# Attention in a hybrid encoder layer: value product ahead of the score in each half step, value weights first in the front stage, and the output stage's barrier ahead of the last stores' landing

## The chip, the cores and the metric

The kernel runs on all 8 cores of one Trainium2 chip. Each core computes one batch element on its own; nothing is exchanged. A core has TensorE (matmuls), VectorE, ScalarE, GpSimd, and SyncE, which here issues most DMAs. The metric is the time on the device in microseconds of the slowest of the eight cores; lower is better.

## What is computed

One layer of an encoder over 4096 tokens of width 1024, per batch element. An RMS norm and one input projection feed three branches: A, softmax attention with 8 query heads and 2 key/value heads of 128 channels; B, a gated delta rule in both directions, in chunks of 64 tokens; M, cross attention to 256 memory tokens. Their results are gated by silu(z), projected back, normalised and added to x.

```python
h = rms_norm(x, norm_pre_w)
aq, ak, av, bqkv, ba, bb, mq, z = split(h @ w_in)
aq = rope(rms_norm(aq, q_norm_w)); ak = rope(rms_norm(ak, k_norm_w))
y_a = softmax(aq @ ak.T * 128 ** -0.5) @ av          # 8 heads, 2 kv heads
q, k, v = split(silu(centred_conv(bqkv)))
y_b = rms_norm(delta_rule(l2(q), l2(k), v, g, beta)   # forward
               + flip(delta_rule(flip(...))))         # backward
y_m = softmax(mq @ mk.T * 128 ** -0.5) @ mv          # memory tokens
mix = concat(y_a, y_b, y_m) * silu(z)
x = x + rms_norm(mix @ w_out, norm_post_w)
```

## The kernel before, in words

The program of a core has four stages, each closed by a barrier of all engines: front (`stage_front`), projections, convolution, gates and memory attention (`stage_proj`), attention and delta rule (`stage_main`), output (`stage_out`). Every engine's program is written out by hand, with semaphores between them; each engine runs its own in order. On TensorE a wait is an instruction of its own ahead of the matmul.

**Front.** It works on tiles of 128 tokens (32 of them, NT) and blocks of 512 (8, NB). SyncE loads the x tiles and six pieces of 256 columns of `w_in` (`load_wq`). ScalarE takes the sum of squares of a tile (`stats`), VectorE scales it (`normal`), TensorE transposes it (`turn`), and ScalarE or VectorE copies the result into `hT` (`evac`). There are five projection steps u per block (four pairs of query heads, one of keys); each is followed by `sums` (sums of squares), by VectorE's four rotary products into `ra`, GpSimd's subtract and add, and a scaling. From the second step of a block on TensorE also makes one tile of values (`values`). GpSimd casts each weight piece into `wq` (`cast`), and the value and gate weights into `wv`; in the kernel before it does the latter after its first rotary step. SyncE's load of x tile t waits until VectorE has scaled the tile whose buffer it takes.

**Attention and delta rule.** Attention goes in 86 blocks of up to three query tiles, each over 32 key tiles, that is in 2752 half steps hh. TensorE makes the score of half step hh (one matmul of 384 columns, line 1718) four half steps ahead of its use, ScalarE the exponential (line 1747), and TensorE the value products of it (three matmuls of 129 columns, line 1734). There are four score banks in PSUM, so the score of hh + 4 waits, like the value product of hh, for the exponential of hh (semaphore `a_p`). Between the half steps pieces of the delta rule are laid by the list below: seven per chunk of 64 tokens, with 64 chunks (each step takes one of either direction). b1 to b4 are bursts of small matmuls on 64x64 parts of the array (line 1261 and others), z2, z3 and z4 are four matmuls of 128 columns each. Bursts are spread evenly, about ten half steps apart; z4 lies 0.3 of the way from b1 to b2, z2 0.6 of the way from b3 to b4, z3 0.6 of the way from b4 to the next b1.

```python
UNITS = ("b1", "z4", "b2", "b3", "z2", "b4", "z3")
WITHIN = {"z4": 0.3, "z2": 0.6, "z3": 0.6}
```

**Output.** 32 tiles of 128 tokens: TensorE transposes the mixed rows (line 1862), VectorE gates them, TensorE projects them (line 1878). In the kernel before SyncE waits, as its last act in `stage_main`, for all stores of y to have landed (semaphores `d_y` and `y_out`), and joins the barrier after that.

Of the kernel before, what the change touches and what calls it, by code (L numbers as in the profile page):

```python
# [126 lines left out]
def stage_front(c, hT, wst, wbf):  # L127
# [4 lines left out]
    with contextlib.ExitStack() as st:  # L132
# [19 lines left out]
        vst = [T("vst%d" % i, [128, 256], BF16) for i in range(2)]  # L152
        f_par, f_wg = c.sem("f_par"), c.sem("f_wg")
# [3 lines left out]
        f_wl = [S("f_wl%d" % i) for i in range(4)]  # L157
# [4 lines left out]
        q_out, v_out = c.q_out, [S("v_out0"), S("v_out1")]  # L162
# [11 lines left out]
        def sp_program():  # L174
# [20 lines left out]
            def store_v(t):  # L195
                sp.wait_ge(f_vc, t + 1)
                sp.dma_start(out=c.v_s[t * 128:(t + 1) * 128, :], in_=vst[t % 2][:]).then_inc(v_out[t % 2], 16)

            def load_wq(i, need=0):
# [3 lines left out]
                sp.dma_start(out=wst[w][:, :, c0:c0 + 256], in_=w_in_v[:, :, src:src + 256]).then_inc(f_wl[i % 4], 16)  # L203
# [13 lines left out]
            load_wq(3)  # L217
            load_wq(4, 2)
            load_x(6)
            load_wq(5, 4)  # L220
# [13 lines left out]
            for i in range(2):  # L234
                sp.wait_ge(v_out[i], 16 * (NT // 2))

        def pool_program():
            pool.dma_start(out=npre[:, :, 0], in_=c.npre_d).then_inc(f_par, 16)
            pool.dma_start(out=nw[:], in_=c.qkw_d).then_inc(f_par, 16)
            pool.dma_start(out=wgf, in_=w_in_v[:, :, 3072:3088]).then_inc(f_wg, 16)  # L240
            pool.wait_ge(f_par, 32)
# [10 lines left out]
            cast(0, 1, 0, 256)  # L252

# [6 lines left out]
            for u in range(NU):  # L260
                b = u % NR
                if u == 1:
                    pool.wait_ge(f_wl[3], 16)
                    cast(2, 4, 1, 0)
                if u == 2:
                    pool.wait_ge(f_wl[0], 32)
                    cast(1, 2, 0, 0)
                if u == 3:
                    pool.wait_ge(f_wl[1], 32)
# [29 lines left out]
        def pe_program():  # L299
# [28 lines left out]
            for u in range(NU):  # L328
# [14 lines left out]
                if tile_of(u) < NT:  # L343
# [12 lines left out]
        def act_program():  # L356
# [30 lines left out]
            for u in range(NU):  # L387
# [12 lines left out]
                if pr >= 1:  # L400
                    t = 4 * tb + pr - 1
                    act.wait_ge(f_val, t + 1)
                    if t >= 2:
                        act.wait_ge(v_out[t % 2], 16 * (t // 2))
# [3 lines left out]
                    act.copy(vst[t % 2][:], ps[:, 7, 0:256]).then_inc(f_vc, 1)  # L408
            root(NU - 1)

        def dve_program():
# [22 lines left out]
            normal(4)  # L434
            dve.wait_ge(f_par, 32)
            for u in range(NU):
# [14 lines left out]
                if tile_of(u) < NT:  # L451
# [1608 lines left out]
```

## Time and profile before

| what | us |
|---|---|
| median of three runs | 2493.72 |
| fastest, slowest of the three | 2491.38, 2791.33 |
| the profiled execution | 2497.62 |
| its span on the slowest core (core 5) | 2496.1 |
| spans of the other cores | 2475.1 to 2489.5 |

| stage | us from the start of the span | TensorE in it |
|---|---|---|
| front | 0 to about 266 | idle for much of the first 60 us |
| projections, convolution, gates, memory attention | about 266 to 882 | busy |
| attention and delta rule | 882.8 to 2240 | busy but for a few us |
| output | 2240.7 to 2496.1 | busy |

The engine names in the profile are PE (TensorE's matmuls), PEld (its weight loads), DVE (VectorE), ACT (ScalarE), POOL (GpSimd) and SP (SyncE); a q behind a name is the engine's instruction queue. L1718 is line 1718 of the kernel. A row of the timeline is a run of like instructions: start, length from the first's start to the last's end, engine, line, operation, and in brackets the idle time before it and what ended it. Matmuls overlap in it: a matmul's record includes its way through the array, so neighbours begin before it ends.

### The profile page before, as it was taken

Reading aid. Unit: us, or ns where it says so; the run is one execution under the profiler, and the core shown is the slowest. Engines: PE = TensorE matmul, PEld = TensorE weight load, DVE = VectorE, ACT = ScalarE, POOL = GpSimd, SP = SyncE. Lnnn points to the kernel's source line nnn. Section 1 sums busy time; section 2 is a strip of 40 time slices with the busy share of each in tenths; the row PEclk is TensorE's granted clock in tenths of the full one; section 3 lists DMA queues with packets and bytes.
Section 4 is the critical chain, followed back from the end, with each engine's and each line's share of the span. In section 5 each row is a group of like instructions: output and inputs, shape, how many; then the busy total and the mean of one; then the engine's idle time right before and its main releaser. Section 6 shows DMA issues by size and latency. Waiting matters only on the chain. (4 is left out here: it accounts for less than half of the span.)

```text
span 2496.1 us, 88198 instructions; the slowest of 8 cores (2475.1 to 2496.1 us)
## 1 busy us (share of the span) xinstructions
PE 2389.8 (96%) x31454; PEld 1610.9 (65%) x31454; DVE 1587.2 (64%) x2579; ACT 1698.8 (68%) x3984; POOL 1098.4 (44%) x1105
## 2 busy tenths in 40 slices
PE   4899899999999989999999999999999999989998
PEld 2455344564444468888888887787878888764553
DVE  3888688625777636666666666666666666644444
ACT  4687698524434378888888887888888888862221
POOL 5789754322110045555555555555555555410000
PEclk8999999999999999999999999999999999999999
DMA  7654435535112643333334333434333333329883
GB/s 228 191 155 125 125 70 93 120 81 169 66 62 68 155 79 75 86 82 75 86 75 84 76 81 77 67 74 72 72 73 74 73 75 75 100 85 313 276 269 122
DMA packets 332964, 274.84 MB, mean 110 GB/s; under 512 B 172000, under 2 KB 297968, under 8 KB 332288
## 3 DMA queue, kind: packets, MB, share of 16 engines
q1 hardware_dynamic: 320096, 222.94, 37.6%
q0 software_dynamic: 12448, 46.26, 5.6%
q8 instruction: 268, 4.39, 0.8%
q14 instruction: 152, 1.25, 0.3%
HBM read 189.02 MB, written 80.08 MB: 108 GB/s over the span
## 5 line engine op out<-in xcount | busy, mean ns | idle before, releaser
L1747 ACT ACTIVATE sb_pT<-ps 128x384 bf16<-128x384 f32 (+1 forms) x2752 | 1085.5, 527 | 211.4 <-PE ps L1718 207.5
L1734 PE MATMUL ps<-sb_arena,sb_pT 128*128 128x129 bf16 x8192 | 911.3, 220 | 3.7 <-issue 2.6
L1718 PE MATMUL ps<-sb_share,sb_arena 128*128 128x384 bf16 (+1 forms) x2752 | 895.7, 326 | 6.3 <-PEq L1085 4.7
L1734 PEld LDWEIGHTS ps<-sb_arena,sb_pT 128*128 128x128 bf16 x8192 | 690.7, 98 | 179.3 <-issue 6.3
L1718 PEld LDWEIGHTS ps<-sb_share,sb_arena 128*128 128x128 bf16 x2752 | 268.5, 98 | 33.5 <-issue 8.1
L1402 DVE COPY sb_W<-ps 128x512 f32<-128x512 f32 x192 | 132.8, 692 | 238.5 <-PE ps L1261 238.2
L878 PE MATMUL ps<-sb_hT,sb_wbf 128*128 128x512 bf16 x1024 | 237.5, 379 | 1.8 <-DVE sb_fst L1069 1.7
L1261 PE MATMUL ps<-sb_W 64*64 64x128 f32 (+1 forms) x8192 | 216.8, 242 | 5.4 <-issue 5.3
L1261 PEld LDWEIGHTS ps<-sb_W 64*64 64x64 f32 x8192 | 187.2, 134 | 27.1 <-issue 6.8
L825 PE MATMUL ps<-sb_hT,sb_wbf 128*128 128x512 bf16 x752 | 179.7, 383 | 5.2 <-DVE sb_preb L1052 5.2
L982 ACT ACTIVATE sb_sl<-ps 128x512 f32<-128x512 f32 x128 | 76.5, 598 | 157.8 <-PE ps L878 156.9
L878 PEld LDWEIGHTS ps<-sb_hT,sb_wbf 128*128 128x128 bf16 x1024 | 100.0, 98 | 123.1 <-issue 3.2
L1878 PE MATMUL ps<-sb_wo,sb_mx 128*128 128x512 bf16 x768 | 176.5, 379 | 0.0
L1605 POOL TENSOR_TENSOR sb_Sp<-sb_St,sb_EDC 128x512 f32<-128x512 f32 x126 | 129.8, 1040 | 97.4 <-DVE sb_St L1465 97.3
L1885 ACT ACTIVATE sb_junk<-ps 128x1024 bf16<-128x1024 f32 x32 | 32.8, 1025 | 193.9 <-PE ps L1878 193.9
L1069 DVE SCALAR_TENSOR_TENSOR sb_fst<-sb_sl,ps 128x512 bf16<-128x512 f32 x128 | 87.5, 685 | 117.0 <-ACT sb_sl L982 103.3
L338 PE MATMUL ps<-sb_hT,sb_wq 128*128 128x512 bf16 x640 | 149.4, 388 | 5.8 <-POOL sb_wq L246 4.8
L1574 POOL TENSOR_TENSOR sb_EA<-sb_msk,sb_BETA 128x256 f32<-128x256 f32 x64 | 39.2, 612 | 224.6 <-DVE sb_MT L1427 224.6
L1878 PEld LDWEIGHTS ps<-sb_wo,sb_mx 128*128 128x128 bf16 x768 | 73.9, 98 | 83.8 <-issue 0.7
L1611 POOL TENSOR_TENSOR sb_osq<-sb_osum 128x512 f32<-128x512 f32 x32 | 33.3, 1039 | 212.5 <-DVE sb_osum L1476 212.5
L1464 DVE TENSOR_TENSOR sb_Sb<-sb_Sp,ps 128x512 bf16<-128x512 f32 x126 | 86.6, 687 | 62.7 <-PE ps L1355 61.3
L1852 POOL DMA_DIRECT2D out<-sb_yt x32 | 17.1, 535 | 247.3 <-DVE sb_yt L1907 247.3
(236 smaller groups left out, 4142.5 us busy)
## 6 DMA issues: line engine op xcount, KB each, us to landing
sb_arena<-w_in POOLq DMA_DIRECT2D x8, 2048.0 KB, 11.4
szT_s<-sb_fst SPq DMA_DIRECT2D x128, 128.0 KB, 1.9
sb_share<-gr_s SPq DMA_DIRECT2D x128, 128.0 KB, 3.9
sb_sz<-szT_s SPq DMA_DIRECT2D x32, 512.0 KB, 9.5
out<-sb_yt POOLq DMA_DIRECT2D x32, 512.0 KB, 7.3
sb_xt<-x SPq DMA_DIRECT2D x31, 512.0 KB, 4.7
sb_BQ<-qk_s SPq DMA_DIRECT2D x84, 128.0 KB, 2.9
sb_KV<-kv_s SPq DMA_DIRECT2D x84, 128.0 KB, 3.0
```

The costliest lines, as they stand in the source:

```text
L338: i = pe.matmul(ps[:, bk(u, s), :], wq[:, kc, 2 * pr + s, :], hT[:, kc, tb * 512:(tb + 1) * 512], start=(kc == 0), stop=(kc == 7))
L825: i = pe.matmul(ps[:, s % 2, :], wbf[g % 2][:, kc, hs(cl)], hT[:, kc, tb * 512:(tb + 1) * 512], start=(kc == 0), stop=(kc == 7))
L878: i = pe.matmul(ps[:, s % 3, :], wbf[ZW[g]][:, kc, hs(cl)], hT[:, kc, tb * 512:(tb + 1) * 512], start=(kc == 0), stop=(kc == 7))
L1069: dve.scalar_tensor_tensor(out=fst[s % 4][:], in0=th[s % 4][:], scalar=1.0, in1=ps[:, s % 3, :], op0=ALU.add, op1=ALU.mult).then_inc(z_f, 1)
L1261: i = pe.matmul(XY[cols, h, slot], weights(rows, h), moving(rows, h), start=True, stop=True)
L1402: dve.tensor_copy(W[k % 2][:, :, 0:2], XY[:, :, 0:2]).then_inc(v_l[k], 1)
L1464: dve.tensor_tensor(Sb[(cc + 1) % 2][:, d], Sp[:, d], Z, ALU.add).then_inc(v_sb, 1)
L1605: pool.tensor_tensor(Sp[:, d], St[:, d], edc(cc, p), ALU.mult).then_inc(g_sp, 1)
L1718: pe.matmul(ps[:, hh % 4, 0:w * 128], kT[g][:, n * 128:(n + 1) * 128], qt[b % 2][:, 0:w * 128], start=True, stop=True).then_inc(a_s, 1)
L1734: i = pe.matmul(acc(a), pT[hh % NP][:, hs(a)], vp[g][:, kt, 0:129], start=(kt == 0 and a == 0), stop=(kt == NT - 1 and a == w - 1))
L1747: act.activation(out=pT[hh % NP][:, 0:w], in_=ps[:, hh % 4, 0:w], func=AF.Exp, scale=SCALE).then_inc(a_p, 1)
L1878: i = pe.matmul(ps[:, (t % 2) * 2 + hf, :], lhsT, wo[:, kc, hf * 512:(hf + 1) * 512], start=(kc == 0), stop=(kc == 15))
```

## The change

1. In `stage_main` TensorE makes in each half step first the three value products and then the score four half steps ahead. Before it was the other way round.
2. In `stage_front` GpSimd casts the value and gate weights right after the first two casts of query weights, before the first rotary step. The load semaphores are three instead of four, so the fourth weight piece waits for the first cast, the fifth for the second, and the sixth for the value weights. TensorE makes the transposes of tile 4 after the second projection step instead of after the first, and VectorE scales tile 4 after its first four rotary products instead of before them. The values are staged in four buffers instead of two.
3. The waits for the landing of the y stores move from the end of `stage_main` to `stage_out`, behind SyncE's loads of the second block and before its first load of y. `yq` and `yb` are placed first in the stage's memory.

```diff
@@ stage_front, SyncE
             load_wq(2)
             load_x(5)
-            load_wq(3)
-            load_wq(4, 2)
+            load_wq(3, 2)
+            load_wq(4, 4)
             load_x(6)
-            load_wq(5, 4)
+            sp.wait_ge(f_wv, 2)
+            load_wq(5)
@@ stage_front, GpSimd
             cast(0, 1, 0, 256)
+            pool.tensor_tensor(wv[:, :, 256:272], wgf, npre[:].to_broadcast([128, 8, 16]), ALU.mult).then_inc(f_wv, 1)
+            pool.wait_ge(f_wl[2], 16)
+            pool.tensor_tensor(wv[:, :, 0:256], wst[1][:, :, 256:512], npre[:].to_broadcast([128, 8, 256]), ALU.mult).then_inc(f_wv, 1)
...
-                if u == 0:
-                    pool.wait_ge(f_wl[2], 16)
-                    pool.wait_ge(f_wg, 16)
-                    pool.tensor_tensor(wv[:, :, 256:272], wgf, npre[:].to_broadcast([128, 8, 16]), ALU.mult).then_inc(f_wv, 1)
-                    pool.tensor_tensor(wv[:, :, 0:256], wst[1][:, :, 256:512], npre[:].to_broadcast([128, 8, 256]), ALU.mult).then_inc(f_wv, 1)
@@ stage_front, TensorE
-                if tile_of(u) < NT:
+                if u == 1:
+                    turn(4)
+                if u >= 1 and tile_of(u) < NT:
                     turn(tile_of(u))
@@ stage_front, VectorE
             evac(3)
-            normal(4)
...
                 if tile_of(u) < NT:
+                    if u == 0:
+                        normal(4)
                     if tile_of(u) + 1 < NT:
                         normal(tile_of(u) + 1)
@@ stage_main, TensorE
                 pe.wait_ge(a_p, hh + 1)
-                if hh + 4 < NH:
-                    scores(hh + 4)
                 if kt == 0 and b > 0:
                     pe.wait_ge(a_y, 2 * b)
                 for a in range(w):
                     i = pe.matmul(acc(a), pT[hh % NP][:, hs(a)], vp[g][:, kt, 0:129], start=(kt == 0 and a == 0),
                                   stop=(kt == NT - 1 and a == w - 1))
                 i.then_inc(a_o, 1)
+                if hh + 4 < NH:
+                    scores(hh + 4)
@@ stage_main, SyncE, and stage_out, SyncE
-            for j in range(2):
-                sp.wait_ge(d_y[j], 32 * (H // 2))
...
-            for j in range(2):
-                sp.wait_ge(y_out[j], stored(NBLK - 2 + (NBLK + j) % 2))
...
                 load_block(1)
+            for landed, count in c.y_landed:
+                sp.wait_ge(landed, count)
```

TensorE around one burst of the delta rule in `stage_main`, before the change. `sb_share` and `sb_arena` in a score hold the queries and keys, `sb_arena` in a value product the values, `sb_pT` the exponentials:

```order
L1718 MATMUL ps<-sb_share,sb_arena 128x384
L1734 MATMUL ps<-sb_arena,sb_pT4 128x129 x3
L1718 MATMUL ps<-sb_share,sb_arena 128x384
L1734 MATMUL ps<-sb_arena,sb_pT5 128x129 x3
L1261 MATMUL ps<-sb_W1 64x128 x8
L1261 MATMUL ps<-sb_W1 64x64 x8
L1261 MATMUL ps<-sb_X5,sb_NI5 64x64 x8
L1301 MATMUL ps<-sb_BQ2 64x128 x8
L1718 MATMUL ps<-sb_share,sb_arena 128x384
```

The same place after it (scores are line 1717, value products 1731, the burst 1262 and 1302):

```order
L1731 MATMUL ps<-sb_arena,sb_pT4 128x129 x3
L1717 MATMUL ps<-sb_share,sb_arena 128x384
L1731 MATMUL ps<-sb_arena,sb_pT5 128x129 x3
L1717 MATMUL ps<-sb_share,sb_arena 128x384
L1262 MATMUL ps<-sb_W1 64x128 x8
L1262 MATMUL ps<-sb_W1 64x64 x8
L1262 MATMUL ps<-sb_X5,sb_NI5 64x64 x8
L1302 MATMUL ps<-sb_BQ2 64x128 x8
L1731 MATMUL ps<-sb_arena,sb_pT0 128x129 x3
```

The burst is now preceded by a score and followed by three value products; before, it was preceded by products and followed by a score.

GpSimd at the start of `stage_front` before the change, from the second cast of query weights (`sb_wq`) on; `sb_ra` is the rotary step, `sb_wv` the value and gate weights:

```order
L246 TENSOR_TENSOR sb_wq<-sb_arena,sb_npre 128x8x128 [waits f_wl1]
L246 TENSOR_TENSOR sb_wq<-sb_arena,sb_npre 128x8x128
L286 TENSOR_TENSOR sb_ra<-sb_ra 128x512 [waits f_ra]
L287 TENSOR_TENSOR sb_ra<-sb_ra 128x512
L291 TENSOR_TENSOR sb_wv<-sb_wbf,sb_npre 128x8x16 [waits f_wl2,f_wg]
L292 TENSOR_TENSOR sb_wv<-sb_arena,sb_npre 128x8x256
L246 TENSOR_TENSOR sb_wq<-sb_arena,sb_npre 128x8x128 [waits f_wl3]
```

And after it:

```order
L247 TENSOR_TENSOR sb_wq<-sb_arena,sb_npre 128x8x128 [waits f_wl1]
L247 TENSOR_TENSOR sb_wq<-sb_arena,sb_npre 128x8x128
L254 TENSOR_TENSOR sb_wv<-sb_wbf,sb_npre 128x8x16
L256 TENSOR_TENSOR sb_wv<-sb_arena,sb_npre 128x8x256 [waits f_wl2]
L290 TENSOR_TENSOR sb_ra<-sb_ra 128x512 [waits f_ra]
L291 TENSOR_TENSOR sb_ra<-sb_ra 128x512
L247 TENSOR_TENSOR sb_wq<-sb_arena,sb_npre 128x8x128 [waits f_wl0]
```

The two multiplications into `sb_wv` now stand before the first rotary step, whose wait `f_ra` is for VectorE.

SyncE's queue at the border between `stage_main` and `stage_out`, before the change (`sb_yb` and `sb_yq` are the last results of the delta rule and of attention, `sb_sz` and `sb_ofst` the second block of the output):

```order
L1236 DMA y_s<-sb_yb 64x512 [waits v_yb]
L1236 DMA y_s<-sb_yb 64x512
L1826 DMA sb_sz<-szT_s 128x4x512 [waits d_y0,d_y1,y_out0,y_out1,barrier_Pool_Activation_PE_DVE_SP_release]
L1826 DMA sb_sz<-szT_s 128x4x512 x3
L1827 DMA sb_ofst<-mixT_s 128x4x512
L1832 DMA sb_ym<-y_s 128x1536
```

And after it:

```order
L1239 DMA y_s<-sb_yb 64x512 [waits v_yb]
L1239 DMA y_s<-sb_yb 64x512
L1825 DMA sb_sz<-szT_s 128x4x512 [waits barrier_Pool_Activation_PE_DVE_SP_release]
L1825 DMA sb_sz<-szT_s 128x4x512 x3
L1826 DMA sb_ofst<-mixT_s 128x4x512
L1831 DMA sb_ym<-y_s 128x1536 [waits y_out0,y_out1,d_y0,d_y1]
```

The four waits for landings stand behind the barrier and the five loads, at the first load of y.

## Rows read from the trace of the kernel before

**Rows 1.** The page, busy us, share of the span and instructions of each engine.

```profile
PE 2389.8 (96%) x31454; PEld 1610.9 (65%) x31454; DVE 1587.2 (64%) x2579; ACT 1698.8 (68%) x3984; POOL 1098.4 (44%) x1105
```

**Rows 2.** Busy time by stretch: PE, PEld, DVE, ACT, POOL, clock, DMA share, GB/s.

```profile
1000.00:1400.00 400.00, 397.88 (x7604) 324.47 (x7594) 266.09 (x505) 333.15 (x850) 223.71 (x256) 1.00 0.37 79
```

**Rows 3.** Lines 1718 and 1734: duration min/median/max in ns, first and last start.

```profile
L1718 PE MATMUL ps<-sb_share,sb_arena x2752: 269/326/528, 882.8 to 2231.7; 128*128 128x384 bf16 x192, 128*128 128x256 bf16 x5
L1734 PE MATMUL ps<-sb_arena,sb_pT x8192: 217/220/315, 884.4 to 2232.9; 128*128 128x129 bf16 x200
```

**Rows 4.** Timeline of PE between bursts b2 and b3: start, length.

```profile
1499.07 0.34 PE L1718 MATMUL ps<-sb_share,sb_arena 128*128 128x384 bf16 x1
1499.24 0.33 PE L1734 MATMUL ps<-sb_arena,sb_pT 128*128 128x129 bf16 x3
1499.41 0.33 PE L1718 MATMUL ps<-sb_share,sb_arena 128*128 128x384 bf16 x1
...
1502.07 0.33 PE L1718 MATMUL ps<-sb_share,sb_arena 128*128 128x384 bf16 x1
...
1502.44 0.32 PE L1718 MATMUL ps<-sb_share,sb_arena 128*128 128x384 bf16 x1
```

**Rows 5.** Timeline of ACT in the same stretch.

```profile
1499.50 4.33 ACT L1747 ACTIVATE sb_pT<-ps 128x384 bf16<-128x384 f32 x11 [0.87 <-PE ps L1718]
```

**Rows 6.** Line 1747: duration min/median/max in ns; idle us and times before it.

```profile
L1747 ACT ACTIVATE sb_pT<-ps x2752: 378/524/627, 883.4 to 2232.1; 128x384 bf16<-128x384 f32 x192, 128x256 bf16<-128x256 f32 x5
...
  PE ps L1718: 207.5, 226
```

**Rows 7.** Timeline of PE at a burst and at a z piece.

```profile
2188.06 0.33 PE L1734 MATMUL ps<-sb_arena,sb_pT 128*128 128x129 bf16 x3
2188.32 0.90 PE L1261 MATMUL ps<-sb_W 64*64 64x128 f32 x32
...
2191.97 0.39 PE L1355 MATMUL ps<-sb_vn,sb_ktl 128*128 128x128 bf16 x4
2192.19 0.33 PE L1718 MATMUL ps<-sb_share,sb_arena 128*128 128x384 bf16 x1
```

**Rows 8.** Timeline of PE in stage_proj, from full matmuls to 64x64 ones.

```profile
332.16 1.89 PE L825 MATMUL ps<-sb_hT,sb_wbf 128*128 128x512 bf16 x8
333.97 1.27 PE L788 MATMUL ps<-sb_preb,sb_dg 64*64 64x512 bf16 x20
```

**Rows 9.** Timeline of all engines at the border to the output stage.

```profile
2236.64 1.07 SPq L1236 DMA_DIRECT2D y_s<-sb_yb  x2
2240.51 2.79 SPq L1826 DMA_DIRECT2D sb_sz<-szT_s  x4
...
2240.69 2.72 PE L1862 MATMUL ps<-sb_identb,sb_ofst 128*128 128x128 bf16 x24 [7.57 <-PEq L1785]
```

**Rows 10.** Waits of SP's queue from 2200 to 2260: us, times, longest.

```profile
SPq L1251 <- DMA y_s<-sb_yb: 2.3, 1, 2.3
```

**Rows 11.** Timeline of all engines in the front, 34 to 50 us.

```profile
34.46 3.68 SPq L178 DMA_DIRECT2D sb_xt<-x  x1
...
38.85 0.74 DVE L416 TENSOR_SCALAR sb_share<-sb_xt,sb_ss 128x1024 bf16<-128x1024 f32 x1
39.08 1.63 POOL L286 TENSOR_TENSOR sb_ra<-sb_ra 128x512 f32<-128x512 f32 x1 [11.82 <-DVE sb_ra L448]
...
41.89 0.40 POOL L291 TENSOR_TENSOR sb_wv<-sb_wbf,sb_npre 128x128 bf16<-128x128 f32 x1
42.25 3.60 POOL L292 TENSOR_TENSOR sb_wv<-sb_arena,sb_npre 128x2048 bf16<-128x2048 f32 x1
43.41 1.06 ACT L359 ACTIVATE sb_share<-sb_xt 128x1024 bf16<-128x1024 f32 x1 [6.81 <-DMA sb_xt<-x]
...
46.29 1.01 PE L305 MATMUL ps<-sb_identb,sb_share 128*128 128x128 bf16 x8 [8.96 <-ACT sb_hT L367]
...
49.81 3.61 PE L338 MATMUL ps<-sb_hT,sb_wq 128*128 128x512 bf16 x16 [0.70 <-POOL sb_wq L246]
```

More of the change, by code:

```diff
@@ L151, in stage_front @@
         qst = [c.share[:, 3072 + 1024 * i:4096 + 1024 * i].rearrange("p (s t) -> p s t", s=2) for i in range(2)]
-        vst = [T("vst%d" % i, [128, 256], BF16) for i in range(2)]
-        f_par, f_wg = c.sem("f_par"), c.sem("f_wg")
+        vst = [c.EDC[:].rearrange("p q a m h o -> p (q a m h o)").bitcast(BF16)[:, 256 * i:256 * i + 256] for i in range(4)]
+        f_par = c.sem("f_par")
         S = c.front_sem
@@ L156, in stage_front @@
         n_ss, n_hb, n_tr, n_ev = S("n_ss"), S("n_hb"), S("n_tr"), [S("n_ev0"), S("n_ev1")]
-        f_wl = [S("f_wl%d" % i) for i in range(4)]
+        f_wl = [S("f_wl%d" % i) for i in range(3)]
         f_wq, f_wv, f_rope = S("f_wq"), S("f_wv"), [S("f_rope0"), S("f_rope1")]
@@ L161, in stage_front @@
         f_ra, f_uv, f_q = S("f_ra"), S("f_uv"), [S("f_q0"), S("f_q1")]
-        q_out, v_out = c.q_out, [S("v_out0"), S("v_out1")]
+        q_out, v_out = c.q_out, [S("v_out%d" % i) for i in range(4)]
         g_cp = c.g_cp
@@ L233, in sp_program @@
             store_q(NU - 1)
-            for i in range(2):
-                sp.wait_ge(v_out[i], 16 * (NT // 2))
+            for i in range(4):
+                sp.wait_ge(v_out[i], 16 * (NT // 4))
         def pool_program():
@@ L239, in pool_program @@
             pool.dma_start(out=nw[:], in_=c.qkw_d).then_inc(f_par, 16)
-            pool.dma_start(out=wgf, in_=w_in_v[:, :, 3072:3088]).then_inc(f_wg, 16)
-            pool.wait_ge(f_par, 32)
+            pool.dma_start(out=wgf, in_=w_in_v[:, :, 3072:3088]).then_inc(f_par, 16)
+            pool.wait_ge(f_par, 48)
             def cast(k, pr, b, c0):
@@ L1124, in stage_main @@
         qt = c.qt
+        yq = [T("yq%d" % i, [128, 3, 128], BF16) for i in range(2)]
+        yb = [T("yb%d" % i, [128, 4, 128], BF16) for i in range(2)]
         pT = [T("pT%d" % i, [128, 384], BF16) for i in range(NP)]
         rec = [T("rec%d" % i, [128, 3, 1], F32) for i in range(2)]
-        yq = [T("yq%d" % i, [128, 3, 128], BF16) for i in range(2)]
         BQ = [c.BQ0] + [T("BQ%d" % i, [128, 2, 8, 64], BF16) for i in range(1, 3)]
@@ L1156, in stage_main @@
         sso = T("sso", [128, 3, 4, 1], F32)
-        yb = [T("yb%d" % i, [128, 4, 128], BF16) for i in range(2)]
         wos = c.sz0[:].rearrange("p a i -> p (a i)").bitcast(F32).rearrange("p (k n) -> p k n", k=4)
@@ L1192, in stage_main @@
         stored = lambda b: 16 * sum(len(stores[k]) for k in range(b % 2, b + 1, 2))
+        c.y_landed = [(y_out[j], stored(NBLK - 2 + (NBLK + j) % 2)) for j in range(2)] + [(d_y[j], 32 * (H // 2)) for j in range(2)]
         XY = ps[:, 5:7, :].rearrange("p b (h k i) -> p (b h) k i", h=2, k=4)
```

18 lines of the change are left out of this document (9 added, 9 removed).

## The prediction

> **What bounds the kernel now.** I first read the busy times of the page [rows 1]: TensorE is busy 96% of the span, no other engine above 68%. Then the busy time by stretch [rows 2]: in the stage that holds attention and the delta rule, TensorE is busy 397.88 of 400 us and ScalarE 333.15. The stage runs from the first score at 882.8 to the last value product at 2232.9, 1350.1 us, more than half the kernel [rows 3]. So TensorE sets the end here; the question for the main edit is whether TensorE's order costs or saves TensorE time, and whether ScalarE, which has about 17% to spare on average, is spare at each moment.
>
> The timeline answers that. A half step on TensorE is one score and three value products. Scores follow each other at 0.33 to 0.34 us (1499.07 to 1499.41) as long as nothing else runs [rows 4]. On ScalarE eleven exponentials take 4.33 us, the last of them about 0.53, so one comes every (4.33 - 0.53)/10 = 0.380 us [rows 5]. Between two large bursts of the delta rule ScalarE is therefore the slower of the two, by 0.380 - 0.334 = 0.046 us for each half step, and lives on the lead that the burst gave it. In the stretch shown the lead is just used up: the eleventh score starts at 1502.44, 0.37 after the tenth at 1502.07, so 0.03 late [rows 4]. The arithmetic confirms whose fault it is. That score waits for the seventh exponential: 1499.50 + 6 x 0.380 = 1501.78, plus its 0.524 [rows 6] = 1502.30. It starts 0.14 after that. I use 0.14 us below as the time from the end of an exponential to the matmul that waited for it.
>
> **The change, part by part.**
>
> *Value product first, score second.* The same matmuls run and the same waits are made; only the score of half step hh + 4 moves behind the three products of hh. Nothing changes while TensorE runs ahead. After a burst, however, ScalarE has emptied its scores and stands still until the next one; it was idle for TensorE 226 times, 207.5 us in all [rows 6]. Before, the first instruction after the burst is that score. Now three products stand ahead of it: 1499.24 to 1499.41 is their share of a half step, 0.17 us [rows 4]. ScalarE restarts 0.17 later, and its lead is smaller by 0.17.
>
> Lead before: the first exponential of the stretch is asked for four half steps after its score, at 1499.07 + 4 x 0.334 = 1500.41. It is ready at 1499.50 + 0.52 + 0.14 = 1500.16. Lead 0.25, and six more half steps cost 6 x 0.046 = 0.28: late by 0.03, as seen. Lead after: 0.08. It is gone after two half steps, and at the end of the stretch the products are 0.28 - 0.08 = 0.20 late. So an uninterrupted stretch of eleven half steps costs 0.17 more. Only one stretch of each chunk is uninterrupted: seven pieces of delta work are placed per chunk, and z4, z2 and z3 fall inside the other three stretches (the list UNITS, with b2 directly before b3). There are 64 chunks: 64 x 0.17 = 10.9 us.
>
> In the other stretches a small piece gives ScalarE time back: z3 takes 2192.19 - 2191.97 = 0.22 us of TensorE [rows 7]. With z4 (after three half steps) the lead is 0.08 + 0.22 - 0.28 = 0.02 at the end, no loss. With z2 and z3 (after six) it dips to about -0.01 first: 128 x 0.01 = 1.5 us at most. Together **+12.4 us**. The bounds are from the same rows. Below: 0, if ScalarE catches up somewhere that I don't see. Above: every one of the 226 restarts costs 0.17, 38 us. I take 12.4 because the slip at the end of the uninterrupted stretch shows that its lead is spent, while no slip stands in the rows of the other kind.
>
> One thing could turn this into a gain. A burst of the delta rule uses 64x64 parts of the array. Its first matmul starts late. A value product lasts 0.22 in the records [rows 3], so the last of three begins at 2188.06 + 0.33 - 0.22 = 2188.17, and the burst at 2188.32, 0.15 later [rows 7]. Among themselves the products follow at (0.33 - 0.22)/2 = 0.055. So the change of form costs 0.09. Now a score, 0.16 long, stands before the burst instead of a product. Would it hide those 0.09? The projection stage says no [rows 8]: after eight matmuls of 512 columns (the last begins at 332.16 + 1.89 - 0.38 = 333.67) the first 64x64 one begins at 333.97, 0.30 later, which is the 0.21 at which these matmuls follow each other, (1.89 - 0.38)/7, plus 0.09. The addition follows the matmul whatever its length. I price it at nothing; the bound is 256 bursts x 0.09 = 24 us gained. The Trainium skill (TensorE: Matmul & The Clock Gate, "Step-by-step: what each phase is for") says that the queue pulls LDWEIGHTS ahead of running matmuls if row groups don't conflict or the background weight buffer is the target; by that alone the score would cover the burst's first weight load and the sum would be 24 us lower, and the rows of the projection stage [rows 8] speak against it.
>
> *Output's barrier earlier.* SyncE stored the last yb from 2236.64 to 2237.71 and then waited 2.3 us for it to land before it joined the barrier [rows 9, 10]; TensorE's first transposes of the output stage began at 2240.69. Now SyncE joins at once and makes the same waits behind the five loads of block 1, the first four of which took 2.79 us to issue, so the store has landed by then. Nothing is queued behind them but loads of y and x that need them. TensorE is the bound from there to the end, so the gain is **-2.3 us**; bounds 0 and -2.8 (2240.51 - 2237.71).
>
> *Front: value weights first.* Two multiplications on GpSimd (41.89 to 42.25 + 3.60 = 45.85) move from after the first rotary step to before it, into a gap of 11.82 us that ended at 39.08 [rows 11]. They need the third weight piece. I expect them to end near 36 us, covered. That makes the key weights ready 4 us earlier, but nothing is waiting for them alone: ScalarE waits for the x tile that lands at 43.41, copies the transposed tile after it, and only then TensorE goes on at 46.29; its next projection, at 49.81, needs the second transposes and the value product first. The gain is at most the 0.70 us that this projection waited for the weights, and GpSimd's own next step waits for VectorE's products of that chain, not for the weights. Against it: the normalisation of tile 4 moves behind VectorE's four rotary products, to about 38.85 + 0.74 = 39.6, and SyncE's load of tile 7 needs its buffer, so that load goes from 34.46 to 39.6, 5.1 us later. Two weight pieces of 1 MB and tile 6 stand ahead of it in the same queue either way, and tile 6 itself lands only at 43.41, so I expect tile 7 to land at nearly the same time. I take 0 for the front, with -4 (all of the moved work) and +5 (all of the later load) as bounds. Four value stages instead of two remove no wait that I could find.
>
> **Sum.** The profiled execution took 2497.6 us (span 2496.1 and 1.5 around it); + 12.4 - 2.3 + 0 = 2507.7. The median of the three runs, 2493.7, is 3.9 lower, so I forecast 2507.7 - 3.9 = 2503.8, rounded to **2504 us**.
>
> **The rivals.**
>
> 1. *ScalarE has enough slack; the order is neutral.* For it: ScalarE is idle 17% of the stage, and the slip before is only 0.03 us per uninterrupted stretch. Against it: the lead of 0.25 and the loss of 0.17 come from adjacent rows. Time: 2493.7 - 2.3 = 2491, slightly faster.
> 2. *The score hides the change of form before each burst.* For it: the score is longer than the 0.09. Against it: [rows 8]. Time: 2491 + 12 - 24 = 2479, faster than before. It decides if the gap from score to burst is under 0.21 instead of 0.25.
> 3. *Every restart costs.* The later scores also make the exponentials late where other ScalarE work of the delta rule stands between them. Time: 2491 + 38 = 2529, slower. It decides if the lead is used up in the stretches with a small piece too. For it: 226 restarts; against: no slip in those stretches now.
> 4. *The front is worse:* the later load of tile 7 starves ScalarE once, +5: 2509.
>
> **How the numbers follow.** My forecast (attention + 6 to + 18, so 2497 to 2510) gets 0.62, rival 1 0.18, rival 2 0.07, rival 3 0.08, rival 4 0.05. The likeliest one's own range is 2497 to 2510. The range that leaves out no more than two in ten reaches to rival 1 with its spread and part of the way to rival 3: 2487 to 2515. Two per cent, about what a measurement of this kernel can tell from no change, is 50 us; below 2444 no case leads (0.01), and above 2544 only something worse than rival 3 (0.02). So 0.97 for within 2%.
>
> **What would show it.** In the profile after: first score to last value product 1362 us instead of 1350; in a stretch between b2 and b3 about four scores or products in a row at 0.38 us; ScalarE's start after a burst about 0.6 us after the burst's end instead of 0.43. Barrier: the output's first transposes begin about 0.7 us after the last yb store's issue ends, instead of 2240.69 - 2237.71 = 2.98. Front: tile 6 still lands near 43 us and the last of the front's projections begins within 1 us of before. I am wrong if the stage takes 1350 or less (rival 1 or 2, told apart by the gap from score to burst), or if the products slip in stretches with z4.

## The result, and the profile after

| what | before | after |
|---|---|---|
| median, us | 2492.81 | 2512.80 |
| fastest, slowest, us (ten runs each) | 2487.89, 2791.33 | 2499.58, 2747.09 |
| the profiled execution, us | 2497.62 | 2512.17 |
| its spans over the cores, us | 2475.1 to 2496.1 | 2488.3 to 2510.6 |

The ratio of after to before is 1.0057, with an interval from 1.0041 to 1.0074: the change costs 10 to 18 us, about 14, which is within 2%. It is the ratio, not the distance of the medians (20 us), that the parts below are held against. On the chip of the first four experiments the times of every kernel, the one before included, fell into two groups about 25 us apart, and where the longer one was traced (core 3 of `output_alone`) the granted clock was 0.81 from 140 to 260 us and the front took 284.6 us instead of 257.1 on core 1. So stages of the traces are compared as well.

The page after, busy times of the engines:

```profile
PE 2405.8 (96%) x31454; PEld 1604.4 (64%) x31454; DVE 1580.8 (63%) x2579; ACT 1700.2 (68%) x3984; POOL 1099.0 (44%) x1105
```

And its windows view of the stretch that [rows 2] show, with the same columns (each page shows its slowest core, here core 7, before core 5):

```profile
1000.00:1400.00 400.00, 396.35 (x7494) 318.71 (x7491) 262.42 (x497) 328.51 (x837) 223.09 (x255) 1.00 0.36 80
```

The clock is full in both, and every engine does a little less: in the same 400 us TensorE gets 7494 matmuls done where it was 7604. A share of 396.35 of 400 hides this, since a matmul's record is longer than its distance to the next. So the start times have to be looked at.

Scores, value products and exponentials after (views of the three lines on core 7, to be held against [rows 3] and [rows 6]):

```profile
L1717 PE MATMUL ps<-sb_share,sb_arena x2752: 271/326/527, 884.1 to 2246.3; 128*128 128x384 bf16 x192, 128*128 128x256 bf16 x5
...
L1731 PE MATMUL ps<-sb_arena,sb_pT x8192: 217/220/315, 885.2 to 2247.4; 128*128 128x129 bf16 x200
...
L1746 ACT ACTIVATE sb_pT<-ps x2752: 379/514/609, 884.5 to 2246.7; 128x384 bf16<-128x384 f32 x192, 128x256 bf16<-128x256 f32 x5
...
  PE ps L1717: 222.0, 277
```

No instruction got longer. The stage lasts 2247.4 - 884.1 = 1363.3 us on the slowest core, and ScalarE now stood still for TensorE 222.0 us instead of 207.5. By the same two marks, and two more, the whole kernel divides as follows. This table is worked out from the start times in the traces of all eight cores, one execution of either kernel; each entry is the median over the cores, with the range in brackets. The front is taken up to the first matmul with a weight of the next stage (`sb_wbf`, line 351 before, 350 after).

| stage, us | before | after | difference |
|---|---|---|---|
| front: start to the first matmul with a weight of the projection stage | 258.4 (254.7 to 261.0) | 259.5 (254.5 to 263.2) | +1.1 |
| projections, convolution, gates, memory attention: from there to the first score | 620.2 (618.8 to 622.5) | 620.8 (617.1 to 621.7) | +0.6 |
| attention: first score to last value product | 1342.3 (1337.3 to 1350.1) | 1357.0 (1353.4 to 1363.3) | +14.7 |
| border: last value product to output's first transposes | 7.0 (6.9 to 7.9) | 5.7 (5.5 to 6.6) | -1.3 |
| output: from there to the end | 255.8 (255.3 to 256.5) | 255.9 (255.1 to 256.7) | +0.1 |

The differences add up to +15.2; medians don't add up exactly, and the median span of a core moved by 11.0 (2486.3 to 2497.3), that of the slowest by 14.5. All lie in the 10 to 18 of the ratio. The loss is in the attention stage: nothing else moved by more than the cores differ, except the border.

**A stretch between b2 and b3.** Timeline of PE on core 7, from the end of burst b2 to the start of b3, ten half steps:

```profile
1488.03 0.41 PE L1302 MATMUL ps<-sb_BQ 128*64 128x128 bf16 x8
1488.37 0.34 PE L1731 MATMUL ps<-sb_arena,sb_pT 128*128 128x129 bf16 x3
1488.55 0.33 PE L1717 MATMUL ps<-sb_share,sb_arena 128*128 128x384 bf16 x1
1488.72 0.33 PE L1731 MATMUL ps<-sb_arena,sb_pT 128*128 128x129 bf16 x3
...
1490.05 0.33 PE L1731 MATMUL ps<-sb_arena,sb_pT 128*128 128x129 bf16 x3
1490.22 0.33 PE L1717 MATMUL ps<-sb_share,sb_arena 128*128 128x384 bf16 x1
1490.38 0.33 PE L1731 MATMUL ps<-sb_arena,sb_pT 128*128 128x129 bf16 x3
1490.55 0.33 PE L1717 MATMUL ps<-sb_share,sb_arena 128*128 128x384 bf16 x1
1490.76 0.33 PE L1731 MATMUL ps<-sb_arena,sb_pT 128*128 128x129 bf16 x3
...
1491.15 0.33 PE L1731 MATMUL ps<-sb_arena,sb_pT 128*128 128x129 bf16 x3
...
1491.53 0.33 PE L1731 MATMUL ps<-sb_arena,sb_pT 128*128 128x129 bf16 x3
1491.70 0.33 PE L1717 MATMUL ps<-sb_share,sb_arena 128*128 128x384 bf16 x1
1491.95 0.90 PE L1262 MATMUL ps<-sb_W 64*64 64x128 f32 x32
```

And ACT in it:

```profile
1488.98 3.95 ACT L1746 ACTIVATE sb_pT<-ps 128x384 bf16<-128x384 f32 x10 [1.04 <-PE ps L1717]
```

Follow the first of each three products. They come at 0.33 to 0.35 us up to 1490.38; then at 1490.76, 1491.15 and 1491.53, which is 0.38, 0.39 and 0.38. That is ScalarE's pace: (3.95 - 0.53)/9 = 0.380. The lead that ScalarE had is used up after seven half steps, and from then on each costs 0.05. ScalarE began at 1488.98, 0.61 after TensorE's first matmul behind the burst (1488.37); before it was 1499.50 - 1499.07 = 0.43 [rows 4, 5]. The score stands 0.18 behind the products, and the rest is as before.

**How much of this there is.** I went through the start times of every core and took as waiting what a value product or score begins later than its pace, 0.163 us after a score and 0.057 after a product, with 3 ns of tolerance, and 0.010 more for the second matmul behind a piece of delta work. It is an interpretation of start times, not a record. A stretch is what lies between two bursts; the first and last eight are left out.

| waiting within the stretches, us per core (median) | before | after |
|---|---|---|
| b2 to b3, no piece within (62 stretches) | 2.4 | 11.6 |
| with a piece in the first four half steps (75) | 0.7 | 3.3 |
| with a piece later (110) | 0.2 | 2.6 |
| all (median of the cores' sums) | 4.7 | 18.2 |

The first line is the same on all cores, 2.2 to 2.8 before and 11.4 to 12.7 after. The increase in the stage, +14.7, is thus 9.2 + 2.6 + 2.4 = 14.2 of waiting (13.5 by the medians of the cores' sums); +1.9 from the last matmul of a burst to what follows it (262 times, 41.6 us in place of 39.7); -2.3 inside the bursts (302.9 us of start-to-start time in place of 305.2); and 0.9 left over, with the sixteen stretches that are left out.

The same tally by length, the mean over all cores of the waiting in one stretch:

| stretch (number), us | before | after |
|---|---|---|
| b2 to b3, eleven half steps (36) | 0.06 | 0.23 |
| b2 to b3, ten (19) | 0.01 | 0.15 |
| b2 to b3, eight (7) | 0.02 | 0.06 |
| piece in the first four, eleven half steps (36) | 0.04 | 0.10 |
| piece in the first four, ten or eight (39) | 0.00 | 0.01 |

So the loss depends on how many half steps follow once the lead is gone: in the longest stretches without a piece it is 0.17 each, and those with z4 lose only where they have eleven half steps too.

The +1.9 is no slower start of a value product: from the last matmul of a burst to it there are 0.152 us in the median, as to the score before. It comes from a few products, three of them at the start of a block of attention. There TensorE must wait until VectorE has read out the sums of the last block (semaphore `a_y`). On core 5, before and after:

```profile
898.24 0.34 PE L1718 MATMUL ps<-sb_share,sb_arena 128*128 128x384 bf16 x1
899.01 0.33 PE L1734 MATMUL ps<-sb_arena,sb_pT 128*128 128x129 bf16 x3 [0.43 <-DVE sb_yq L1770]
```

```profile
895.91 0.33 PE L1731 MATMUL ps<-sb_arena,sb_pT 128*128 128x129 bf16 x3 [0.54 <-DVE sb_yq L1769]
```

Before, this wait stood between the score and the product, 0.77 us from one to the other; after, it stands between the burst and the product, 0.76 us from one to the other, and the score comes only behind both. Over the stage the first products of a block waited 1.7 us behind a score before, and 0.2 there and 1.8 behind a burst after. So the wait has moved, and by itself it costs about 0.3 us more than before.

**The border.** Core 5, the core of [rows 9]: the last store's issue, the first load behind the barrier, the first transposes.

```profile
2235.78 1.07 SPq L1239 DMA_DIRECT2D y_s<-sb_yb  x2
2237.35 2.62 SPq L1825 DMA_DIRECT2D sb_sz<-szT_s  x4
...
2237.55 1.76 PE L1863 MATMUL ps<-sb_identb,sb_ofst 128*128 128x128 bf16 x15 [5.30 <-PEq L1784]
```

From the end of the store's issue, 2236.85, to the transposes there are 0.70 us; there were 2.98. The wait for the landing is gone from SyncE's list, and no wait for y comes in its place.

**The front** on core 7:

```profile
24.98 0.40 POOL L254 TENSOR_TENSOR sb_wv<-sb_wbf,sb_npre 128x128 bf16<-128x128 f32 x1
...
29.08 3.60 POOL L256 TENSOR_TENSOR sb_wv<-sb_arena,sb_npre 128x2048 bf16<-128x2048 f32 x1 [3.69 <-DMA sb_arena<-w_in]
...
35.69 1.64 POOL L290 TENSOR_TENSOR sb_ra<-sb_ra 128x512 f32<-128x512 f32 x1 [3.01 <-DVE sb_ra L448]
36.28 0.34 SPq L178 DMA_DIRECT2D sb_xt<-x  x1
...
40.77 1.06 ACT L360 ACTIVATE sb_share<-sb_xt 128x1024 bf16<-128x1024 f32 x1 [7.57 <-DMA sb_xt<-x]
...
43.65 1.01 PE L304 MATMUL ps<-sb_identb,sb_share 128*128 128x128 bf16 x8 [6.58 <-ACT sb_hT L368]
...
46.21 1.06 ACT L360 ACTIVATE sb_share<-sb_xt 128x1024 bf16<-128x1024 f32 x1 [1.72 <-DMA sb_xt<-x]
46.27 4.09 PE L337 MATMUL ps<-sb_hT,sb_wq 128*128 128x512 bf16 x14
```

The multiplications into `wv` end at 32.68, before the rotary step can start, and GpSimd still stands idle 3.01 us after them. The projection at 46.27 no longer waits for weights (0.70 before [rows 11]). The load of tile 7 is issued at 36.28. On the same core before:

```profile
31.43 4.23 SPq L178 DMA_DIRECT2D sb_xt<-x  x1
...
46.02 1.06 ACT L359 ACTIVATE sb_share<-sb_xt 128x1024 bf16<-128x1024 f32 x1 [1.56 <-DMA sb_xt<-x]
```

The issue began 4.85 us later but ended only 0.96 later (36.62 in place of 35.66), and ScalarE had the tile at 46.21 in place of 46.02, after a wait of 1.72 in place of 1.56. Tile 6 was used at 40.77 in place of 40.73. Over the cores the front's end moved by +1.1, within its own scatter of 6 to 9 us.

### The profile page after: what moved, and what is told of

It reads as the page before. It is cut to its first block and busy times, and to the rows that moved or that the text cites. A ratio compares the mean times of both kernels' runs of the same rounds, so it can differ in the third digit from the quotient of the medians.

```text
span 2510.6 us, 88198 instructions; the slowest of 8 cores (2488.3 to 2510.6 us)
## 1 busy us (share of the span) xinstructions
PE 2405.8 (96%) x31454; PEld 1604.4 (64%) x31454; DVE 1580.8 (63%) x2579; ACT 1700.2 (68%) x3984; POOL 1099.0 (44%) x1105
## 5 line engine op out<-in xcount | busy, mean ns | idle before, releaser
L1746 ACT ACTIVATE sb_pT<-ps 128x384 bf16<-128x384 f32 (+1 forms) x2752 | 1086.5, 526 | 223.4 <-PE ps L1717 222.0
L1731 PEld LDWEIGHTS ps<-sb_arena,sb_pT 128*128 128x128 bf16 x8192 | 625.6, 97 | 190.4 <-issue 13.4
## 6 DMA issues: line engine op xcount, KB each, us to landing
sb_arena<-w_in POOLq DMA_DIRECT2D x8, 2048.0 KB, 11.6
```

The lines of the kernel that those rows point to most:

```text
L1731: i = pe.matmul(acc(a), pT[hh % NP][:, hs(a)], vp[g][:, kt, 0:129], start=(kt == 0 and a == 0), stop=(kt == NT - 1 and a == w - 1))
L1746: act.activation(out=pT[hh % NP][:, 0:w], in_=ps[:, hh % 4, 0:w], func=AF.Exp, scale=SCALE).then_inc(a_p, 1)
```

## The experiments

All are edits of the kernel before, unless said otherwise. "Stage" is the attention stage as in the table above, the median of eight cores with the range; before is the one trace shown above. Where one run was made, the stages of its trace are the result.

**Each part alone.** First the order of products and scores, nothing else:

```diff
                 pe.wait_ge(a_p, hh + 1)
-                if hh + 4 < NH:
-                    scores(hh + 4)
...
                 i.then_inc(a_o, 1)
+                if hh + 4 < NH:
+                    scores(hh + 4)
```

> Only the value product first and the score second; front and barrier as before. My theory (lead of ScalarE over TensorE after a burst, shorter by 0.17 us): the stage from first score to last value product 1342 to 1355-1358 us in the median of the cores, the waits of the value products about 18 to 20 us in all, the kernel + 12 to + 16 us. Rival 'the slower time is that of the front or of the barrier': no change here.

Stage 1354.7 (1352.5 to 1360.5), +12.4; waiting 16.3 (18 to 20 had been expected), of it 11.5 between b2 and b3. Border 7.1, front 258.0, output 255.8: unchanged. Ratio 1.0060 (1.0016 to 1.0104). So the order alone has the whole loss. The changed kernel's stage was 2.3 longer than this one's in the same order; its waiting was 1.9 more. That is how far two traces of one order differ.

Second the output part, number 3 of the change, alone:

```diff
@@ stage_main, SyncE
-            for j in range(2):
-                sp.wait_ge(d_y[j], 32 * (H // 2))
...
-            for j in range(2):
-                sp.wait_ge(y_out[j], stored(NBLK - 2 + (NBLK + j) % 2))
...
@@ stage_out, SyncE
                 load_block(1)
+            for landed, count in c.y_landed:
+                sp.wait_ge(landed, count)
```

(`c.y_landed` is the list of the same four waits; `yq` and `yb` move to the front of the stage's memory as in the change.)

> Only the waits for the stores' landing behind the barrier. Theory: from the last value product to the first transposes of the output 1.3 us less in the median of the cores, 2.3 on a core that waited as long as core 5; the kernel - 1 to - 2.5 us. Rival 'what is saved at the barrier is lost to the later loads of y': the gap shrinks and the output stage grows by as much, no change in all.

Border 5.6 in place of 7.0, stage 1341.8. In time it can't be told from the kernel before: 1.0031 (0.9984 to 1.0077). The border differs by core because the landing does. Before, core 5 waited 2.3 us for it [rows 10], but core 1, in the same trace, less (waits of SP's queue from 2200 to 2260):

```profile
SPq L1251 <- DMA y_s<-sb_yb: 1.4, 1, 1.4
```

Core 5's border went from 7.8 to 5.5, the 2.3 it had waited; core 1's from 6.9 to 5.5, the 1.4 that it had waited.

Third the front part, number 2 of the change, alone, and then front and output together without the new order. In each the edit is the part of the diff shown under "The change".

```diff
@@ stage_front, GpSimd
             cast(0, 1, 0, 256)
+            pool.tensor_tensor(wv[:, :, 256:272], wgf, npre[:].to_broadcast([128, 8, 16]), ALU.mult).then_inc(f_wv, 1)
+            pool.wait_ge(f_wl[2], 16)
+            pool.tensor_tensor(wv[:, :, 0:256], wst[1][:, :, 256:512], npre[:].to_broadcast([128, 8, 256]), ALU.mult).then_inc(f_wv, 1)
```

> Only the front's edits. Theory: its gain is covered by the wait for x tile 6 and its loss by the queue ahead of tile 7; the front ends within 1 us of before in the median of the cores, the kernel within 2 us of before. Rival 'the later load of tile 7 starves ScalarE': + 3 to + 5 us. Rival 'the cast was on the path': - 2 to - 4 us.

> Both other parts without the new order, that is the changed kernel with the score first again. Theory: before less 1 to 2.5 us, so the best of these four; the stage of attention 1342 us as before.

Front alone: front 258.2 (-0.2), stage 1341.4, border 7.1; ratio 0.9979 (0.9939 to 1.0020). Both: front 258.6 (254.4 to 282.8; +0.2), stage 1341.7, border 5.6. Of the latter only a median of 2550.13 over six runs exists and no ratio; that it is the fastest version is not shown by times, and by stages its gain is the 1.4 of the border. The front is worth nothing that can be seen. With these, four traces have the old order throughout: their stages are 1341.4 to 1342.3 in the median, their waiting 2.4 to 2.7 between b2 and b3 and 4.2 to 4.7 in all. So the medians of single traces scatter far less than the cores do.

**Where the loss arises.** The prediction puts it into the stretches between b2 and b3, a quarter of the half steps. One kernel has the old order there and the new one everywhere else, the other the reverse (`long` is the set of half steps from behind b2 to b3; the edit shown is that of the first, and the second has `not in` for `in`):

```diff
                 pe.wait_ge(a_p, hh + 1)
-                if hh + 4 < NH:
+                if hh + 4 < NH and hh in long:
                     scores(hh + 4)
...
                 i.then_inc(a_o, 1)
+                if hh + 4 < NH and not (hh in long):
+                    scores(hh + 4)
```

> Before, with the value product first in all half steps but those between b2 and b3 (683 of 2752), where the score stays first. Theory (the loss is paid only in the stretch that no small piece interrupts): the stage of attention 1345 us in the median of the cores, 1342 with the score first everywhere and 1355 with the value product first everywhere. Rival 'every restart after a burst costs the same': three quarters of the loss stay, 1352 us.

> The reverse: the value product first only between b2 and b3, the score first elsewhere. Theory: most of the loss is back from a quarter of the half steps, the stage 1351 to 1353 us. Rival 'every restart costs the same': 1345 us.

| us | stage | waiting b2 to b3 | piece early | piece late | all |
|---|---|---|---|---|---|
| before | 1342.3 | 2.4 | 0.7 | 0.2 | 4.7 |
| order alone | 1354.7 | 11.5 | 3.3 | 1.6 | 16.3 |
| new order only between b2 and b3 | 1352.5 | 11.9 | 1.0 | 1.4 | 14.5 |
| new order everywhere but there | 1348.4 | 2.5 | 3.5 | 2.0 | 9.3 |

A quarter of the half steps in the new order brings 10.2 us where the whole brings 12.4, and 9.5 of its waiting is where the new order was laid. The other three quarters bring 6.1 (1348.4 where 1345 had been expected), more than the at most 1.5 that had been foreseen; of it 4.6 is waiting by the last column, and 1.8 stands behind the bursts, nearly all of it the wait for VectorE that has only moved. The two do not add up to 12.4 but to 16.3. They were traced once each, and their cores differ by 10 to 13 us, so the columns of waiting carry the argument: that of b2 to b3 follows the order laid there (2.4 and 2.5, or 11.5 and 11.9), whatever is done elsewhere. A stretch of the kernel with the new order only between b2 and b3, its products there on core 5 (timeline of PE):

```profile
1498.65 0.33 PE L1738 MATMUL ps<-sb_arena,sb_pT 128*128 128x129 bf16 x3
...
1498.98 0.33 PE L1738 MATMUL ps<-sb_arena,sb_pT 128*128 128x129 bf16 x3
...
1499.36 0.33 PE L1738 MATMUL ps<-sb_arena,sb_pT 128*128 128x129 bf16 x3
...
1499.74 0.33 PE L1738 MATMUL ps<-sb_arena,sb_pT 128*128 128x129 bf16 x3
...
1500.13 0.33 PE L1738 MATMUL ps<-sb_arena,sb_pT 128*128 128x129 bf16 x3
...
1500.51 0.33 PE L1738 MATMUL ps<-sb_arena,sb_pT 128*128 128x129 bf16 x3
```

That is 0.33 and then four times 0.38 or 0.39: 0.2 late at the end, in the words of the prediction.

**Is it the restart alone?** If only ScalarE's first exponential after a burst counted, one early score behind each burst would cure it. This kernel makes the score first only in the half step right behind a burst (`big`), and second in all others:

```diff
-                if hh + 4 < NH:
+                if hh + 4 < NH and hh in big:
                     scores(hh + 4)
...
+                if hh + 4 < NH and not (hh in big):
+                    scores(hh + 4)
```

> The value product first, but in the first half step after each large burst the score first, so that ScalarE restarts as early as before. Theory (what counts is the lead over the whole stretch: the second score is still 0.17 us later, and ScalarE waits for that one): only 0.05 us per stretch comes back, the stage 1351 to 1354 us. Rival 'the loss is the late restart itself': the stage 1342 to 1345 us.

Stage 1354.6 (1348.1 to 1357.4), as the order alone, where 1351 to 1354 had been expected; waiting 9.1 between b2 and b3 instead of 11.6 in the changed kernel, 14.6 in all. Between b2 and b3 on core 7 (timelines of PE and of ACT):

```profile
1489.05 0.34 PE L1718 MATMUL ps<-sb_share,sb_arena 128*128 128x384 bf16 x1
1489.23 0.51 PE L1735 MATMUL ps<-sb_arena,sb_pT 128*128 128x129 bf16 x6
1489.57 0.33 PE L1718 MATMUL ps<-sb_share,sb_arena 128*128 128x384 bf16 x1
```

```profile
1489.49 4.06 ACT L1750 ACTIVATE sb_pT<-ps 128x384 bf16<-128x384 f32 x10 [0.87 <-PE ps L1718]
```

ScalarE restarts 0.44 after the burst again, but six products now stand before the second score. That one begins 0.52 behind the first, so its exponential can't begin before 0.52 + 0.43 = 0.95 after the burst's end; with the new order throughout it begins at 0.61 + 0.38 = 0.99. Only 0.04 is won, and 62 x 0.04 = 2.5 is just what the waiting fell by. The ten exponentials take 4.06 instead of 3.95 because ScalarE starved once more for the second score. It is the position of all the scores that counts.

**Does it take a slow ScalarE?** The loss should vanish if the exponential is faster than a half step. In a pair of kernels the exponential covers 256 columns instead of 384 (the third query tile is multiplied with ones, so the output differs); one keeps the old order, the other has the new.

```diff
                 act.wait_ge(a_s, hh + 1)
-                w = blocks[hh // HB][2] * 128
+                w = 256
                 act.activation(out=pT[hh % NP][:, 0:w], in_=ps[:, hh % 4, 0:w], func=AF.Exp, scale=SCALE).then_inc(a_p, 1)
@@ dve_program
+            for k in range(NP):
+                dve.memset(pT[k][:, 256:384], 1.0).then_inc(a_one, 1)
...
```

(TensorE and VectorE wait for the six settings to one before they start.)

> Before, but the exponential is taken of 256 of the 384 columns (the third query tile of a block is left out, its weights are the constant 1), so that ScalarE is faster than TensorE in every half step. TensorE's work is unchanged. Theory: the waits of scores and value products for ScalarE are gone, the stage of attention about 1333 to 1338 us.

> The same with the value product first in each half step; again the third query tile's exponential is left out. Theory (the order costs only because ScalarE is slower than TensorE between bursts): within 3 us of the same kernel with the score first. Rival 'the order costs TensorE itself time, by the changes between burst and score': still 12 us more than it.

Old order 1333.8 (1333.1 to 1336.7), new order 1337.0 (1335.7 to 1339.4): a difference of 3.2 instead of 12.4. Waiting is 0.9 and 1.6, of it 0.2 and 0.5 between b2 and b3. The line of exponentials and the last products of a b2 to b3 stretch, new order, core 5:

```profile
L1748 ACT ACTIVATE sb_pT<-ps x2752: 364/384/478, 884.1 to 2219.2; 128x256 bf16<-128x256 f32 x197
```

```profile
1481.11 0.33 PE L1733 MATMUL ps<-sb_arena,sb_pT 128*128 128x129 bf16 x3
1481.28 0.33 PE L1718 MATMUL ps<-sb_share,sb_arena 128*128 128x384 bf16 x1
1481.44 0.33 PE L1733 MATMUL ps<-sb_arena,sb_pT 128*128 128x129 bf16 x3
1481.61 0.33 PE L1718 MATMUL ps<-sb_share,sb_arena 128*128 128x384 bf16 x1
1481.77 0.33 PE L1733 MATMUL ps<-sb_arena,sb_pT 128*128 128x129 bf16 x3
1481.94 0.33 PE L1718 MATMUL ps<-sb_share,sb_arena 128*128 128x384 bf16 x1
1482.20 0.90 PE L1261 MATMUL ps<-sb_W 64*64 64x128 f32 x32
```

To the last half step the products come at 0.33. The late score is still there, but nearly all that it cost is gone. Of the 3.2 that are left, 0.7 is waiting and 0.8 lies inside the bursts (301.8 in place of 301.0); behind the bursts there is 1.8 more (41.5 in place of 39.7), but that is again the moved wait for VectorE, and the first products of a block wait 1.4 less behind a score. The rest of the 3.2 I can't place. It also shows what the lead is worth: in the old order the stage fell by 8.5 us (1342.3 to 1333.8), of which the waits that vanish are 3.8, and 4.2 lie inside the bursts (305.2 to 301.0).

**A shorter stretch.** If the last half step of the uninterrupted stretch is the one that slips, b3 should lie one half step earlier. This kernel keeps the old order and has the output part as well:

```diff
-                units.append(burst[q])
+                units.append(burst[q] - (u == "b3" and burst[q] % HB != HB - 1))
```

> Score first, the waits for landings behind the barrier, and b3 one half step earlier where it does not close a block, so that the stretch that no small piece interrupts is one half step shorter and the next one longer. Theory: the waits between b2 and b3 (4 us in the trace of before) fall by half, the barrier brings 1.4 us, the kernel 3 to 4 us less than before, the stage 1339 to 1341 us. Rival 'the waits move to the stretch from b3 to b4, or VectorE is late for b3': the stage 1342 us or more.

Stage 1339.8 (1336.5 to 1344.0), -2.5; border 5.7. Waiting: 1.8 between b2 and b3 instead of 2.4 (it was to fall by half), 3.8 in all instead of 4.7. The four traces with b3 at its old place have 2.4 to 2.7 and 4.2 to 4.7, so the waiting did fall, but only 0.6 to 0.9 of the 2.5 is this mechanism, and where the rest comes from is not shown. The ratio is 1.0015 (0.9982 to 1.0047), its median 2491.2 beside 2495.15: no gain that can be measured.

## Why the prediction was right, and where its terms were off

The forecast was 2504 us, 10.1 above its base of 2493.7, and within 2%. Measured is a ratio that makes 14 us, with an interval from 10 to 18; the median of 2512.8 lies in the range (2487 to 2515), near its upper end. That the sum for the order, 12.4, is so near the 12.4 of the order alone and the 14.7 of the changed kernel is in part luck: its larger term was too large and its smaller one too small. Point by point:

**The late score between b2 and b3, +10.9 forecast.** Shown. The changed kernel waits 9.2 more there, on every core alike; the new order laid only there brings +10.2. The mechanism holds in each of its parts: ScalarE starts 0.61 instead of 0.43 after the burst (0.60 foreseen), the products fall to 0.38 steps once the lead is gone, and without ScalarE's deficit of 0.046 per half step 0.3 of it is left. In the 36 stretches of eleven half steps the size is the forecast one, 0.17 each. But the sum took all 64 for stretches of eleven; those of ten, as the one above, and of eight end before as much is lost, and the mean is 9.2/62 = 0.148.

**The other stretches, up to +1.5 forecast.** This term was too small. They wait 2.6 and 2.4 more. The step that failed is the lead in a stretch with z4, "0.02 at the end, no loss", and for z2 and z3 the dip of 0.01: a margin of one or two hundredths was read off two rows and taken as safe for 185 stretches. 5.0/185 = 0.027 each is what they lose on average, and nearly all that the stretches with z4 lose falls on the 36 of eleven half steps, 0.06 more each than before. Slips in stretches with z4 were named in the prediction as a sign of being wrong, and they are there. Other work of ScalarE between the exponentials isn't the reason: in the trace after it does none in these 36 stretches, and next to none in the others. Where the lead falls short of the reckoning stays open.

**Nothing for TensorE's own sequence.** The prediction held that the same matmuls run and the same waits are made. That is so: a value product begins 0.152 us behind a burst, like a score. What it did not name is that the first product of a block also waits for VectorE, and that the score now stands behind this wait as well. That wait shows only about eight times in the stage, and in all it grew by about 0.3 us.

**The change of form before a burst, priced at 0.** Right, and rival 2 is refuted. From score to burst there is 1491.95 - 1491.70 = 0.25 us in the rows above, and 0.255 on average (262 times, 66.9 us); a score's own pace is 0.163, so 0.092 is added, as [rows 7] and [rows 8] gave 0.09 behind products and 512-column matmuls. The score doesn't hide it. The burst's first weight load begins as late as its first matmul, 0.25 behind the score (core 7):

```profile
1491.95 0.76 PEld L1262 LDWEIGHTS ps<-sb_W 64*64 64x64 f32 x32 [0.21 <-issue]
```

The Trainium skill (TensorE: Matmul & The Clock Gate, "Step-by-step: what each phase is for") lets LDWEIGHTS be pulled ahead of running matmuls where row groups don't conflict or the background buffer is the target; by that alone the gap would have been about 0.16, and the trace doesn't bear it out across this change of form.

**Rivals 1 and 3.** Neutral order (1): refuted, the order alone is +12.4 with an interval above 1. Every restart costs 0.17 (3): the whole stage would be 38 longer; it is 14.7. The new order outside b2 to b3 cost 6.1 in the one trace of it, 4.6 by the waiting.

**The barrier, -2.3.** The mechanism is right and the size holds on the core that it was read from (7.8 to 5.5). On five others the border was 6.9 to 7.1 before, as on core 1, where the store landed after 1.4, so the gain is less, -1.3 in the median: the term was mis-sized by taking core 5 as typical.

**The front, 0.** Right by the stages: -0.2 alone, +0.2 with the output part, +1.1 in the changed kernel, against a scatter of several us. Rival 4, tile 7's load, refuted: ScalarE waits 1.72 us for the tile in place of 1.56 on the same core, and TensorE has a projection of 4.09 to do meanwhile.

**The baseline.** The stage was read on core 5 as 1350.1, the slowest of eight; their median is 1342.3. Of the 7.8 by which it is longer, a part is single stalls (waits on core 5 before, from 890 to 2230, the last column is the longest):

```profile
PEld ps L1261 <- issue: 8.1, 11, 1.9
PE ps L1261 <- issue: 6.4, 8, 1.7
PEld ps L1734 <- issue: 5.8, 9, 2.7
```

They fall on other cores in another execution: core 5 after took 1353.4, only 3.3 more, and core 7 1363.3, 26.0 more. A comparison of the same core would have given a false size either way, and the slowest with the slowest gives 13.2, near the 14.7 by chance; that 1362 for the slowest core was met (1363.3) is in part luck, since it rests on the slowest core of one execution.

## What to carry to other kernels

When two engines feed each other through a few buffers and the faster one is the bound, its instruction order decides what the slower one gets done while the faster one is away: put what the slower engine needs first, directly behind each long piece of other work. To see whether it matters, compare the two paces between such pieces, the lead at the restart, and the number of steps until the lead is gone; then count the stretches that are long enough, and don't call a margin of a hundredth safe. Read such small terms from all cores, since one core's stage differs by more than the term.

## What the runs showed of the hardware that was not expected

The first two matmuls behind a burst are slower to follow each other, whichever comes first. Before, a value product began 0.173 us after the score behind a burst and 0.162 after any other; after, the second value product begins 0.067 behind the first, and elsewhere 0.057 (262 times per core in both kernels, medians). Behind the 190 pieces of four matmuls of 128 columns nothing is added, in either order. It shows in the rows above as 0.34 instead of 0.33 for the first three products. Since the 10 ns are paid in both orders, they cost the change nothing. Why is open.

The change of form from full matmuls to those of a burst adds 0.09 us to the pace, behind a product of 129 columns (0.150 in place of 0.057) as behind a score of 384 (0.255 in place of 0.163).
